# A hybrid decoder layer on one core: the merge stage's output projections of the two mixers go from plain products to the seven-product scheme, in pairs of units

### What does this kernel compute?

```python
# h: normed input; o_nsa (tokens x 512), o_gla (tokens x 512): what the two mixers give
y_a = o_nsa.reshape(B, L, NSA_Q) @ w_nsa_o                      # 512 -> 1024
o_gla = rmsnorm(o_gla, gla_norm_g) * silu(r_g)                  # r_g = h @ (512 columns of w_in)
y_b = o_gla.reshape(B, L, GLA_V) @ w_gla_o                      # 512 -> 1024
m_a, m_b = jnp.split(jax.nn.sigmoid(m_g), 2, axis=-1)           # m_g = h @ (2048 columns of w_in)
mix = (m_a * y_a + m_b * y_b) @ w_out                           # merged = m_a*y_a + m_b*y_b
```

### Which lines change?

The mixers' projections now take two units of output features (j, j+1) and two halves of the tokens as a 2 x 2 block product too, with the 512 input features of one mixer split in 2 + 2 blocks: seven products of half the depth (two matmuls a bank instead of four) for each mixer. One turn of the loop is now gates of unit 2it, the first mixer for both units, gates of unit 2it+1, the second mixer for both units. The mixers' products are joined in four tiles of their own (`yp, ya, y11, y22`, where `silu` lay), and the gates multiply them there. VectorE gets four sums of the mixer's outputs (`mixer_sums`, 128x1056 each) for each mixer and turn, GpSimd four sums of mixer weights (`mixer_weight_sums`, 128x256 each); the three tiles of these sums are shared by the two mixers, so they are made anew every turn. GpSimd writes the merged quarters four a turn, all behind the second mixer's joins. The loop is unrolled on every engine. What TensorE waits for at the start of each group is the join that frees its first pair of banks (`before(it, g, "c22")`). The diff, cut to its core:

```diff
+class PairQuarters:
+
+
+    def __init__(self, m, slots, k0, sums):
+        a, b = m.ring[:, slots[0]], m.ring[:, slots[1]]
+        self.slots = slots
+        self.a11, self.a12, self.a21, self.a22 = (a[:, k0:k0 + 2, :], a[:, k0 + 2:k0 + 4, :], b[:, k0:k0 + 2, :],
+                                                  b[:, k0 + 2:k0 + 4, :])
+        self.s1, self.s2, self.s4 = sums
+        self.s3 = self.a21
+
...
+    NI = KD // 2
...
+    yp, ya, y11, y22 = spare[8:12]
+    ysum_at = free[:, 10464:10464 + 768].rearrange("p (x k n) -> p x k n", x=3, n=P)
...
+    yq = [PairQuarters(m, (2, 5), HP * i, [ysum_at[:, x] for x in range(3)]) for i in range(2)]
...
+    mixer = [m.zT[:, 0:HP, :], m.oglaT]
+    y_b11, y_t3 = [[o[:, 0:2, HALF * h:HALF * (h + 1)] for o in mixer] for h in range(2)]
+    y_b21, y_b22 = [[o[:, 2:4, HALF * h:HALF * (h + 1)] for o in mixer] for h in range(2)]
+    y_t1, y_t2, y_t4 = [x.rearrange("p (k t) -> p k t", t=HALF) for x in (free[:, 9408:10464], m.acc[:, :], m.ysum[:, :])]
...
+    def before(it, g, name):
+
+        if it == 0 and g == 0:
+            return r_joined(1, name)
+        return joined_at(it, g - 1, name) if g else joined_at(it - 1, YB, name)
+
+    def made_at(it, g, n):
+        return 14 + 28 * it + 7 * g + n
+
+    def copied_at(it, g, n=0):
+        return 2 * NC + 12 * it + (1, 6, 7, 12)[g] + n
+
+    def left_at(it, g, n):
+        return 4 * (2 + 4 * it + (0, 1, 2, 3)[g]) + n
+
+    def banks(it, g):
+        first = (14 + 7 * g) % 4
+        return [(first + x) % 4 for x in range(7)]
 
     def load(sp, j, c, slot):
 
...
+            for it in range(NI):
+                sp.wait_ge(made, made_at(it, G0, 7))
+                if it == NI - 1:
+                    for s in range(2):
+                        sp.dma_start(m.ring[:, s], w_block(I["w_out"][0], s * P)).then_inc(m.w_in[s], 16)
+                    break
+                for c in range(2):
+                    load(sp, 2 * it + 2, c, c)
+                sp.wait_ge(made, made_at(it, G1, 7))
+                for c in range(2):
+                    load(sp, 2 * it + 3, c, 3 + c)
+                sp.wait_ge(made, made_at(it, YB, 7))
+                for c in range(2):
+                    load(sp, 2 * it + 2 + c, 2, 2 + 3 * c)
...
+            def seven(it, g):
+                b = banks(it, g)
+                if g in (G0, G1):
...
+                else:
+                    i = g // 2
+                    q = yq[i]
+                    x11, x21, x22, x1, x2, x3, x4 = y_b11[i], y_b21[i], y_b22[i], y_t1, y_t2, y_t3[i], y_t4
+                    for s in q.slots:
+                        pe.wait_ge(m.w_in[s], 16 * (l1[s] + 3 + 3 * it))
+                    if it == 0 and g == YB:
                         pe.wait_ge(gated, 8)
-                    pe.wait_ge(joined, joined_at(g, "c22", it))
-                    one(m.ring[:, y, 0:HP], m.zT[:, 0:4, 0:HALF], b[7])
-                    one(m.ring[:, y, 0:HP], m.zT[:, 0:4, HALF:T], b[8])
-                    pe.wait_ge(joined, joined_at(g, "c12", it))
-                    one(m.ring[:, y, HP:KD], m.oglaT[:, :, 0:HALF], b[9])
-                    pe.wait_ge(joined, joined_at(g, "c21", it))
-                    one(m.ring[:, y, HP:KD], m.oglaT[:, :, HALF:T], b[10])
+                pe.wait_ge(joined, before(it, g, "c22"))
+                one(q.a11, x11, b[0])
+                one(q.a12, x21, b[1])
+                pe.wait_ge(left, left_at(it, g, 2))
+                if g in (YA, YB):
+                    pe.wait_ge(y_right, 8 * it + 4 * (g // 2) + 4)
+                pe.wait_ge(joined, before(it, g, "c12"))
+                one(q.s2, x2, b[2])
+                pe.wait_ge(joined, before(it, g, "c21"))
+                one(q.s1, x1, b[3])
+                pe.wait_ge(left, left_at(it, g, 3))
+                pe.wait_ge(copied, copied_at(it, g))
+                one(q.s3, x3, b[4])
+                pe.wait_ge(left, left_at(it, g, 4))
+                pe.wait_ge(joined, joined_at(it, g, "c11"))
+                one(q.s4, x22, b[5])
+                pe.wait_ge(joined, joined_at(it, g, "u2"))
+                one(q.a22, x4, b[6])
+
+            for it in range(NI):
+                for g in range(4):
+                    seven(it, g)
...
+            def mixers(it, g):
+                act.wait_ge(made, made_at(it, g, 1))
+                if g == YB:
+                    act.wait_ge(scaled, 8 * it + 4)
+                elif it:
+                    act.wait_ge(scaled, 8 * it)
+                else:
+                    act.wait_ge(gated, 8)
+                act.activation(yp, wide(banks(it, g)[0]), ACT.Copy).then_inc(copied, 1)
+
+            for it in range(NI):
+                gates(it, G0)
+                mixers(it, YA)
+                gates(it, G1)
+                mixers(it, YB)
...
+            def mixer_sums(it, i):
+
+                n = 8 * it + 4 * i
+                if it or i:
+                    dve.wait_ge(made, made_at(it, YA, 7) if i else made_at(it - 1, YB, 7))
+                if it == 0:
+                    if i:
+                        dve.wait_ge(gated, 8)
+                    dve.tensor_tensor(y_t1, y_t3[i], y_b11[i], ALU.subtract).then_inc(y_right, 1)
+                    dve.wait_ge(y_right, n + 1)
+                    dve.tensor_tensor(y_t3[i], y_b22[i], y_t3[i], ALU.subtract).then_inc(y_right, 1)
+                else:
+                    dve.tensor_tensor(y_t1, y_b22[i], y_t3[i], ALU.subtract).then_inc(y_right, 1)
+                    dve.wait_ge(y_right, n + 1)
+                    dve.tensor_tensor(y_t1, y_t1, y_b11[i], ALU.subtract).then_inc(y_right, 1)
+                dve.wait_ge(y_right, n + 2)
+                dve.tensor_tensor(y_t2, y_b22[i], y_t1, ALU.subtract).then_inc(y_right, 1)
+                dve.wait_ge(y_right, n + 3)
+                dve.tensor_tensor(y_t4, y_b21[i], y_t2, ALU.subtract).then_inc(y_right, 1)
...
+                if r == 0:
+                    mixer_sums(0, 0)
+
+            def scale(it, v, y, seen, done):
+                dve.wait_ge(copied, seen)
+                dve.wait_ge(joined, done)
+                dve.tensor_tensor(v, v, y, ALU.mult).then_inc(scaled, 1)
+
+            def join(it, g, tiles, between=lambda name: None):
+                b = banks(it, g)
+                vp, va, v11, v22 = tiles
+                dve.wait_ge(copied, copied_at(it, g))
+                if g == YB:
+                    dve.wait_ge(scaled, 8 * it + 4)
+                elif g == YA and it:
+                    dve.wait_ge(scaled, 8 * it)
+                dve.wait_ge(made, made_at(it, g, 2))
+                add(v11, vp, b[1])
+                between("c11")
+                dve.wait_ge(made, made_at(it, g, 3))
+                add(vp, vp, b[2])
+                dve.wait_ge(made, made_at(it, g, 4))
+                dve.wait_ge(joined, joined_at(it, g, "u2"))
+                add(va, vp, b[3])
+                dve.wait_ge(made, made_at(it, g, 5))
+                add(vp, vp, b[4])
+                dve.wait_ge(joined, joined_at(it, g, "u3"))
+                add(v22, vp, b[3])
+                between("c22")
+                dve.wait_ge(made, made_at(it, g, 6))
+                add(va, va, b[5])
+                between("c12")
+                dve.wait_ge(made, made_at(it, g, 7))
+                add(vp, vp, b[6])
+                between("c21")
+
+            for it in range(NI):
+                join(it, G0, (p[0], a[0], c11[0], c22[0]))
+                join(it, YA, (yp, ya, y11, y22))
+                mixer_sums(it, 1)
+                scale(it, c11[0], y11, copied_at(it, G0, 1), joined_at(it, YA, "c11"))
+                scale(it, a[0], ya, copied_at(it, G0, 3), joined_at(it, YA, "c12"))
+                join(it, G1, (p[1], a[1], c11[1], c22[1]))
+                scale(it, c11[1], yp, copied_at(it, G1, 1), joined_at(it, YA, "c21"))
+                scale(it, a[1], y22, copied_at(it, G1, 3), joined_at(it, YA, "c22"))
+
+                def gate_b(name):
+                    v, y, g, n = {"c11": (p[0], y11, G0, 4), "c22": (c22[1], y22, G1, 2), "c12": (c22[0], ya, G0, 2),
+                                  "c21": (p[1], yp, G1, 4)}[name]
+                    scale(it, v, y, copied_at(it, g, n), joined_at(it, YB, name))
+
+                join(it, YB, (yp, ya, y11, y22), gate_b)
+                if it < NI - 1:
+                    mixer_sums(it + 1, 0)
 
...
+            def mixer_weight_sums(it, g):
+                q = yq[g // 2]
+                if g == YB:
+                    pool.wait_ge(made, made_at(it, YA, 7))
+                elif it:
+                    pool.wait_ge(made, made_at(it - 1, YB, 7))
+                sums(q, left_at(it, g, 0), [16 * (l1[s] + 3 + 3 * it) for s in q.slots])
+
+            def write(it):
+                for x, (u, h) in enumerate(((0, 0), (1, 1), (0, 1), (1, 0))):
+                    out = m.merged[:, 2 * it + u, HALF * h:HALF * (h + 1)].rearrange("p (n t) -> p n t", t=NH)
```

(25 more changed lines are left out.)

### What did one profiled run look like?

The page is one execution under the profiler, slowest core; times in us unless marked ns, Lnnn a source line. Parts: engine busy times, 40 slices in busy tenths (PEclk is TensorE's granted clock), DMA queues, the critical chain, the costliest instruction groups (busy, mean ns, idle before and its releaser), DMA issues. The chain is left out here.

```text
span 2222.6 us, 31408 instructions
## 1 busy us (share of the span) xinstructions
PE 2102.3 (95%) x11690; PEld 1717.3 (77%) x11690; DVE 911.5 (41%) x1801; ACT 450.6 (20%) x975; POOL 527.4 (24%) x522
## 2 busy tenths in 40 slices
PE   5899998898899999999999998999999999999996
PEld 5678886685566667888888777888888888788885
DVE  2542215753466665212121469333333333534445
ACT  2620002322355552100000135010010101000002
POOL 3042110033311115221120662222223222000111
PEclk9999999978899999999999999999999999999998
DMA  9531124446200001021210541211121111122422
GB/s 276 181 101 38 38 54 137 154 121 196 76 1 1 1 2 38 20 57 28 54 31 19 147 140 40 57 38 38 38 57 38 38 38 57 53 85 90 145 90 93
DMA packets 214220, 161.57 MB, mean 73 GB/s; under 512 B 30612, under 2 KB 200118, under 8 KB 213919
## 3 DMA queue, kind: packets, MB, share of 16 engines
q1 hardware_dynamic: 202876, 138.85, 21.6%
q0 software_dynamic: 5024, 18.45, 2.5%
q10 hardware_dynamic: 6210, 2.80, 0.6%
HBM read 146.47 MB, written 16.71 MB: 73 GB/s over the span
## 5 line engine op out<-in xcount | busy, mean ns | idle before, releaser
L3466 DVE TENSOR_TENSOR big<-big,ps 128x264 f32<-128x264 f32 x308 | 131.8, 428 | 352.7 <-PE ps L3114 351.1
L3114 PE MATMUL ps<-hT,ring 128*128 128x264 f32 x1056 | 251.9, 389 | 5.7 <-DVE big L3502 5.7
L3747 PE MATMUL ps<-big,ring 128*128 128x264 f32 x1056 | 239.5, 386 | 3.0 <-PEq L3975 2.5
L3114 PEld LDWEIGHTS ps<-hT,ring 128*128 128x128 f32 x1056 | 202.1, 192 | 41.1 <-ACT hT L3257 6.1
L3747 PEld LDWEIGHTS ps<-big,ring 128*128 128x128 f32 x1056 | 200.4, 190 | 38.3 <-issue 2.8
L3114 PE MATMUL ps<-big,ring 128*128 128x264 f32 x928 | 223.7, 389 | 4.3 <-PEq L3975 4.3
L210 PE MATMUL ps<-hT,ring 128*128 128x264 f32 x912 | 214.1, 392 | 3.9 <-PEq L3975 2.5
L210 PEld LDWEIGHTS ps<-hT,ring 128*128 128x128 f32 x912 | 175.9, 193 | 36.7 <-issue 4.1
L3114 PEld LDWEIGHTS ps<-big,ring 128*128 128x128 f32 x928 | 176.8, 192 | 34.6 <-issue 4.7
L210 PE MATMUL ps<-big,ring 128*128 128x264 f32 x816 | 184.7, 386 | 0.0
L210 PEld LDWEIGHTS ps<-big,ring 128*128 128x128 f32 x816 | 155.0, 190 | 26.5
(11 more groups left out here) (479 smaller groups left out, 2836.4 us busy)
## 6 DMA issues: line engine op xcount, KB each, us to landing
ring<-in_w_ada SPq DMA_DIRECT2D x36, 512.0 KB, 5.5
ring<-in_w_in SPq DMA_DIRECT2D x34, 512.0 KB, 4.8
ring<-in_w_ff_down SPq DMA_DIRECT2D x16, 1024.0 KB, 5.3
ring<-in_w_ff_gate SPq DMA_DIRECT2D x22, 512.0 KB, 4.0
ring<-in_w_ff_up SPq DMA_DIRECT2D x22, 512.0 KB, 5.2
ring<-in_w_out SPq DMA_DIRECT2D x16, 512.0 KB, 5.5
ring<-in_w_ff_down SPq DMA_DIRECT2D x8, 768.0 KB, 4.6
x_kept<-big SPq DMA_DIRECT2D x2, 2112.0 KB, 7.4
```

Source lines behind the costliest of these rows:

```text
L3114: ins = pe.matmul(ps[:, b, 0:NH], w[:, k, :], cols[:, k, :], start=k == 0, stop=k == 3)
L3466: dve.tensor_tensor(to, x, ps[:, bank[j], 0:NH], ALU.add).then_inc(f_joined, 1)
L3747: ins = pe.matmul(ps[:, bank(n, j), 0:NH], w[:, k, :], cols[:, k, :], start=c == 0 and k == 0, stop=c == 2 and k == h - 1)
```

### What were the times without the change?

| what | value |
| --- | --- |
| time, 3 runs | 2230.66 us (2226.97 to 2231.14) |
| the profiled execution | 2224.24 us, its span 2222.6 us |
| TensorE busy | 2102.3 us, 95% of the span |
| VectorE busy | 911.5 us, 41% |
| ScalarE busy | 450.6 us, 20% |
| GpSimd busy | 527.4 us, 24% |
| granted TensorE clock, mean | 0.97 of full speed |
| DMA | 161.57 MB, 73 GB/s |

### Faster or slower?

Faster: a run takes 0.65% less time than it did.

The changed kernel took 2215.34 us (median of 12 runs, 2198.95 to 2222.18) against 2230.02 us for the kernel before (12 runs, 2222.12 to 2242.23): ratio 0.9935, 95% interval 0.9912 to 0.9958, so 14.7 us less by the medians. The forecast was 2215.5 us.

A forecast was written before the change was run, and what follows sets the result against it. The prediction took TensorE to bound the merge loop: 14.1 us for 32 fewer matmuls plus most of a 1.4 us wait, in sum 15 us less, gave 2215.5 us, range 2210 to 2223.

The forecast's parts named there:

- the 64 records: Merge loop: 32 matmuls fewer in four turns, 64 TensorE records of 0.220 us, 14.1 us less.
- a wait of TensorE at the first gates: Before the merge loop: the first gates wait only for an earlier join, so most of 1.4 us goes.
- the stages behind pass the gain on: Stages after the merge stage: bound by TensorE as well, so the 15 us gain should reach the end.
- the 1 to 2 us of waits: Changes of group in the merge loop: hardly a TensorE wait expected, perhaps 1 to 2 us in all.
- The slack of VectorE: Behind a mixer's last product: VectorE has about 12 us of work, TensorE needs the next join 17.8 us on.
- the 2.3 us that I had taken for all: VectorE's eight sums of 1056 columns a turn: up to 2.3 us each, within 46 us of work.
- the strongest danger: Eight mixer group ends: VectorE and GpSimd contention makes TensorE wait over 2.6 us each, 21 us, time 2236 us; slower: 0.02.

### Why was the prediction right?

**The cause.** The kernel got faster by 14.7 us (2230.02 to 2215.34 us, ratio 0.9935) because TensorE, which is busy without a gap in the merge stage, makes 32 matmuls fewer. Shown from both sides: with 32 redundant matmuls put into the changed kernel the ratio to the kernel before was 0.9995 (0.9967 to 1.0022) and the stage grew from 356.2 to 370.4 us; with 32 matmuls cut out of the kernel before, in its old order, the ratio was 0.9929 and the stage shrank from 371.4 to 357.2 us. The loop unrolled alone left it at 371.5 us.

**The sum.** The forecast had 14.1 us for the 64 records and most of 1.4 us for a wait of TensorE at the first gates, 15 us together. What the traces show is three terms:

- The records: 14.2 us (370.4 - 356.2). The forecast's 0.220 us for one record came from a count in a window of 39 us; by the 3.56 us from product to product (16 records), which it used too, it would have been 14.24 us.
- The wait: 1.7 us and not 1.4, as the rows below show.
- About 0.7 us given back, which the forecast did not have. At the end of the stage a join, a multiply (1.26 us) and one merged write (1.29 us) follow TensorE's last product, where before a multiply straight out of PSUM (0.70 us) and two writes (2.55 us together) did; by each kernel's own rows GpSimd's last write ended about 4.0 us after TensorE's last product, 3.4 us before.

The wait in the kernel before (timeline of TensorE):

```profile
903.60 3.72 PE L210 MATMUL ps<-big,ring 128*128 128x264 f32 x16
908.74 7.39 PE L210 MATMUL ps<-hT,ring 128*128 128x264 f32 x32 [1.42 <-DVE big L2874]
915.96 7.28 PE L210 MATMUL ps<-big 128*128 128x264 f32 x32
```

Without a wait one product follows the other by 3.56 us. Here the one that waited began 5.14 us behind the one ahead, 1.58 us late, and the next two took 0.1 us more than two others.

14.2 + 1.7 - 0.7 is the 15.2 us by which the stage became shorter. The forecast then said that the stages behind pass the gain on, since TensorE bounds them too: they took 995.3 to 997.2 us in all seven traces, so they did within 2 us.

**What was luck.** That the forecast of 2215.5 us meets the measured 2215.34 us within 0.2 us is chance. The interval of the ratio is about 5 us to either side, the kernel before itself gave 2230.66 us in 3 runs and 2230.02 us in 12, the misses in the terms (0.1, 0.3 and -0.7 us) partly cancel, and the 1 to 2 us of waits that were expected had not been put into the 15 us. What was right is the mechanism and the size of its main term.

**The slack of VectorE.** The forecast said that 46 us of VectorE's work in a turn of 75 us would hide, because behind a mixer's last product it has 12 us to do and TensorE needs the next join only 17.8 us on. Measured: 40.6 us of work a turn (against 15 before); from the end of the mixer's last product it is 10.3 us until the next group's first join starts, 11.0 us until it is over, and TensorE needs it after 17.6 us. The size of the work was a little overstated, since VectorE's sums of the mixers' outputs took 1.63 us in the mean (52.1 us for 32) and not the 2.3 us that I had taken for all. That the slack is real was tested: two more sums (128x1056) behind each mixer left the stage at 356.2 us, and in a kernel with six more, 10.6 to 11.9 us behind seven of the eight mixer groups, TensorE waited seven times and the stage grew by 41.2 us.

**The 1 to 2 us of waits allowed for** did not come; TensorE waited for no data in the stage. The contention of VectorE and GpSimd that the forecast named as the strongest danger was there (a multiply of 0.71 us took 1.23 us beside a GpSimd add), but what it added stayed inside the slack of 6.6 us (17.6 less 11.0). The forecast put that danger at waits of over 2.6 us at each of eight group ends, 21 us. The kernel with six more sums had about such waits (2.8 and 3.9 us, seven times), and they cost more than their length: 23.9 us of waits came with 16.3 us of slower matmuls.

**What the one profile hides.** The changed kernel's profiled span is just 3.4 us shorter (2219.2 against 2222.6). The unchanged code ahead of the merge stage took 855.2 to 866.0 us in seven traces, and the changed kernel's trace has nearly the longest of them. Comparing the two spans alone, one would have said that three quarters of the gain were lost in the stage; its length shows that none was.

### What carries over to other kernels?

Where TensorE has no gap in a stage, price a saving of matmuls by their spacing. Here it came in full, because each thing that was added for it fitted between the event that releases it and the wait that needs it; the mean load of the other engines does not tell this. A change of order moves such slack from one place to another, so check each change of group, and the last link of the chain at the stage's end. When a gain is near the spread of single executions, compare the length of the stage in the traces and take the ratio from many runs.

### What did the runs show of the hardware that I had not expected?

**A wait of TensorE near 3 us cost more than its length.** In the kernel with six more sums behind each mixer, waits of 2.8 to 3.9 us were each followed by 16 matmul records at a lower granted clock (0.54 to 0.68 in the 5.3 to 6.7 us up to the next product, a mean over a stretch that holds both of its levels, 1.2 and 2.4 GHz): 1.8 to 3.1 us lost behind each, 16.3 us in seven. Behind the change of stage it is the same: 16 records in 6.0 and 6.7 us (granted clock 0.61 and 0.55) behind 4.3 and 5.0 us idle. Behind the wait of 1.4 us in the kernel before, though, the granted clock stayed at 1.00, and 32 records took 7.39 us in place of 7.28. The Trainium skill ("TensorE: Matmul & The Clock Gate", section "What's actually happening") says that the throttled state is the default and that activity releases it; the trace agrees, as the clock is at 1.00 again 5.3 to 6.7 us after TensorE has gone back to work.

**VectorE's operations with both inputs in SBUF slow down beside GpSimd, those with one input in PSUM do not.** Timeline of the changed kernel:

```profile
990.78 0.71 DVE L2982 TENSOR_TENSOR big<-big 128x528 f32<-128x528 f32 x1
991.41 0.70 DVE L2927 TENSOR_TENSOR big<-big,ps 128x528 f32<-128x528 f32 x1
991.57 1.30 POOL L3071 TENSOR_TENSOR big<-big 128x528 f32<-128x528 f32 x1 [4.68 <-DVE big L2982]
992.21 1.23 DVE L2982 TENSOR_TENSOR big<-big 128x528 f32<-128x528 f32 x1
```

A multiply of this form took 0.71 us alone and 1.23 us when a GpSimd add was running, while the 126 joins out of PSUM took 0.69 to 0.71 us each. The Trainium skill ("SBUF — State Buffer", section "Who interferes with whom") says that a VectorE instruction with two SBUF inputs contends with a GpSimd instruction that reads SBUF, and one with at most one SBUF input does not, outside the modes that use both ports; the trace agrees. The section calls the shared ports an exclusive lock; the rows cannot tell an engine that is stopped for a time from one that is slowed down. Moving the gates' multiply from PSUM to SBUF operands went with 32 longer operations of VectorE, 1039 ns in the mean against 704, which cost TensorE nothing here; the one at the stage's end is a part of the 0.7 us given back.
